# Gated block on eight cores: the sum of decayed keys is gathered on GpSimd and VectorE and summed by ones once, the suffix sum stays in its bank, the tile factors are spread earlier

### Which function is being tuned?

```python
h = rms_norm(x, g_pre[l]) * (1.0 + scale) + shift
proj = h @ w_in[l]
(p_in, p_gate, q, k, v, gla_gate, lr_f, lr_b, bg_pool, bg_gla) = jnp.split(proj, split_idx, axis=-1)
...
la_f = (jax.nn.log_sigmoid((lr_f @ gk_up_fwd[l] + gk_bias_fwd[l]).astype(jnp.float32)) / GLA_GATE_NORMALIZER).reshape(b, s, GLA_HEADS, GLA_HEAD_K)
...
k_end = k * jnp.exp(cum[:, :, -1:] - cum)
...
chunk_kv = jnp.einsum('bnjhd,bnjhv->nbhdv', k_end, v)
...
def step(state, inp):
    d, kv = inp
    return d[..., None] * state + kv, state
...
x = x + gate * rms_norm(out, g_post[l])
```

### Which lines change?

1. The product of kd with ones_r (slot 0 of every pair) is gone. GpSimd adds the two tiles of a pair into kd_pair; VectorE adds its forward share, GpSimd its backward share to slot 0 of m_sum. Behind the loop two float32 products with ones sum each over the tokens, and add_shift and spread_shift read the sums from PSUM. The far products of a pair are now 8 (KT) instead of 9 (CS).
2. The suffix sum is carried on in its PSUM bank: tile t adds `farther` times the log decays of tile t-1 to what the bank holds. Where a pair starts, ScalarE has multiplied the bank in place by 0 or 1 (V_KEEP), and GpSimd has done the same to the matrix (farther_kept). acc and its split are gone.
3. dec has two buffers instead of one.
4. TensorE spreads the factors of tile `it`+2 before the far products behind the keys; norm_xt of that tile moves from the start of the next iteration to before the sums of those products; ScalarE splits the low rank product of the next tile at the end of the iteration, behind the first of the shares.

```diff
@@ suffix(t), TensorE
-                pe.wait_ge(acc_ready, b + 1)
-                if t >= 1:
-                    pe.wait_ge(dec_ready, t)
                 bank = ps[:, S_BANK]
                 if s:
-                    pe.matmul(bank, farther_r[:, :], la_hi[0][:, :], start=False, stop=False, skip_group_check=True)
-                    pe.matmul(bank, farther_r[:, :], la_lo[0][:, :], start=False, stop=False, skip_group_check=True)
-                else:
-                    pe.matmul(bank, ones_r[:, :], acc_hi[:, :], start=True, stop=False)
-                    pe.matmul(bank, ones_r[:, :], acc_lo[:, :], start=False, stop=False)
+                    pe.wait_ge(dec_ready, t)
+                    rest = farther_r
+                elif t:
+                    pe.wait_ge(sum_kept, b)
+                    pe.wait_ge(farther_ready, b)
+                    rest = farther_kept
+                if t:
+                    pe.matmul(bank, rest[:, :], la_hi[1 - s][:, :], start=False, stop=False, skip_group_check=True)
+                    pe.matmul(bank, rest[:, :], la_lo[1 - s][:, :], start=False, stop=False, skip_group_check=True)
@@ far_product(n), TensorE
-                    if c == 0:
-                        pe.matmul(bank, ones_r[:, :], hi, start=(e == 0), stop=False)
-                        last = pe.matmul(bank, ones_r[:, :], lo, start=False, stop=(e == 1))
-                    else:
...
@@ the loop, TensorE
+                if it + 2 < FAR + 1:
+                    spread_rstd(it + 2)
                 for n in m_behind(it):
                     far_product(n)
-                if it + 2 < FAR + 1:
-                    spread_rstd(it + 2)
@@ behind channel_product("k", 0), TensorE
-                    pe.wait_ge(m_part_ready, CS * SLOTS)
+                    pe.wait_ge(m_part_ready, KT * SLOTS)
+                    pe.wait_ge(kd_fwd_added, SLOTS)
+                    pe.matmul(ps[:, KD_BANK[0]], ones[:, :], m_sum[0][:, 0, :], start=True, stop=True).then_inc(kd_summed, 1)
+                    pe.wait_ge(kd_bwd_step, 2 * SLOTS)
+                    pe.matmul(ps[:, KD_BANK[1]], ones[:, :], m_sum[1][:, 0, :], start=True, stop=True).then_inc(kd_summed, 1)
@@ decay(t), ScalarE
+                b, s = t // 2, t % 2
                 act.wait_ge(suffix_done, t + 1)
-                if t >= 1:
-                    act.wait_ge(kw_ready, t)
-                act.activation(dec[:, :], ps[:, S_BANK], ACT.Exp, scale=1.0 / NORMALIZER).then_inc(dec_ready, 1)
+                if t >= 2:
+                    act.wait_ge(kw_ready, t - 1)
+                    act.wait_ge(kd_paired, b)
+                act.activation(dec[s][:, :], ps[:, S_BANK], ACT.Exp, scale=1.0 / NORMALIZER).then_inc(dec_ready, 1)
+                if s and b + 1 < SLOTS:
+                    act.activation(ps[:, S_BANK], ps[:, S_BANK], ACT.Copy, scale=vecs[:, V_KEEP + b + 1:V_KEEP + b + 2]).then_inc(sum_kept, 1)
@@ the loop, ScalarE
-                if it < FAR:
-                    act.wait_ge(lr_done, it + 1)
-                    if it >= 1:
-                        act.wait_ge(z_done, it)
-                    act.activation(lr_split[:, :], ps[:, R_BANK, 0:P], ACT.Identity, bias=lr_shift[:, :]).then_inc(lr_hi_ready, 1)
+                if it == 0:
+                    low_rank_hi(0)
...
-                if it % 2 == 0 and it < FAR:
-
-                    b = it // 2
-                    if b >= 1:
-                        act.wait_ge(suffix_done, 2 * b)
-                    act.wait_ge(acc_summed, 3 * b + 1)
-                    act.activation(acc_hi[:, :], acc[:, :], ACT.Copy).then_inc(acc_hi_ready, 1)
...
+                if it + 1 < FAR and not m_behind(it):
+                    low_rank_hi(it + 1)
                 for i, n in enumerate(m_behind(it)):
                     bwd_share(n)
+                    if i == 0 and it + 1 < FAR:
+                        low_rank_hi(it + 1)
@@ stage KEYS, ScalarE
-                act.wait_ge(m_bwd_added, CS * SLOTS)
+                act.wait_ge(kd_summed, 2)
                 if c > 2:
                     act.wait_ge(m_full[1], c - 2)
-                act.activation(shift_part[c % 2][:, :], m_sum[1][:, 0, :], ACT.Copy, scale=h_shift[:, c - 1:c]).then_inc(shift_spread, 1)
-
+                act.activation(shift_part[c % 2][:, :], ps[:, KD_BANK[1]], ACT.Copy, scale=h_shift[:, c - 1:c]).then_inc(shift_spread, 1)
+
+            take("k", 0, k_own[:, 0:2, :], ACT.Copy)
+            split_gk(SLOTS + 1)
             spread_shift(1)
             spread_shift(2)
-            take("k", 0, k_own[:, 0:2, :], ACT.Copy)
-            split_gk(SLOTS + 1)
+            split_chunk(2)
             spread_shift(3)
-            split_chunk(2)
             spread_shift(4)
+            own_soft_plus(0)
             spread_shift(5)
-            own_soft_plus(0)
             spread_shift(6)
@@ the loop, VectorE
+            def add_kd_fwd(b):
+
+                dve.wait_ge(kd_paired, b + 1)
...
+                dve.scalar_tensor_tensor(m_sum[0][:, 0, :], kd_pair[:, :], vecs[:, V_FWD + b:V_FWD + b + 1],
+                                         m_sum[0][:, 0, :], ALU.mult, ALU.add).then_inc(kd_fwd_added, 1)
...
-                if 1 <= it and it + 1 < HALO_TILE - 1:
-                    norm_xt(it + 1)
...
+                if it % 2 and 3 <= it < FAR:
+                    add_kd_fwd((it - 3) // 2)
                 if 1 <= it < FAR:
                     split_kw(it - 1)
...
                     split_gk(it // 2 + 1)
+                if it + 2 <= FAR:
+                    norm_xt(it + 2)
...
                 for i, n in enumerate(behind):
                     fwd_share(n)
@@ stage KEYS, VectorE
-                dve.scalar_tensor_tensor(m_sum[0][:, c, :], m_sum[0][:, 0, :], h_shift[:, c - 1:c], m_sum[0][:, c, :],
+                dve.wait_ge(kd_summed, 2)
+                dve.scalar_tensor_tensor(m_sum[0][:, c, :], ps[:, KD_BANK[0]], h_shift[:, c - 1:c], m_sum[0][:, c, :],
                                          ALU.mult, ALU.add).then_inc(m_full[0], 1)
@@ the loop, GpSimd
+            def keep_farther(b):
...
+                pool.tensor_tensor(farther_kept[:, :], farther_r[:, :].bitcast(F32), vecs[:, V_KEEP + b:V_KEEP + b + 1].broadcast_to([P, P]),
+                                   ALU.mult).then_inc(farther_ready, 1)
+
+            def pair_kd(b):
+
+                pool.wait_ge(kd_ready, 2 * b + 2)
+                if b >= 1:
+                    pool.wait_ge(kd_fwd_added, b)
+                    pool.wait_ge(kd_bwd_step, 2 * b)
+                pool.tensor_tensor(kd_pair[:, :], dec[0][:, :], dec[1][:, :], ALU.add).then_inc(kd_paired, 1)
+
+            def add_kd_bwd(b):
...
+                pool.tensor_tensor(kd_bwd[:, :], kd_pair[:, :], vecs[:, V_BWD + b:V_BWD + b + 1].broadcast_to([P, DK]),
+                                   ALU.mult).then_inc(kd_bwd_step, 1)
+                pool.wait_ge(kd_bwd_step, 2 * b + 1)
+                pool.tensor_tensor(m_sum[1][:, 0, :], m_sum[1][:, 0, :], kd_bwd[:, :], ALU.add).then_inc(kd_bwd_step, 1)
...
-                    if it % 2 == 0:
-                        pool.wait_ge(acc_hi_ready, b + 1)
-                        pool.tensor_tensor(acc_lo[:, :], acc[:, :], acc_hi[:, :].bitcast(F32), ALU.subtract).then_inc(acc_ready, 1)
...
-                    pool.tensor_tensor(acc[:, :], acc[:, :], la[it % 2][:, :], ALU.add).then_inc(acc_summed, 1)
...
+                if it % 2 and it >= 3:
+                    add_kd_bwd((it - 3) // 2)
+                if it % 2 == 0 and 2 <= it <= FAR:
+                    pair_kd(it // 2 - 1)
+                if it % 2 and it < FAR - 1:
+                    keep_farther(it // 2 + 1)
```

More of the change, by code:

```diff
@@ L144, in build_program @@
     ones = buf("ones", [P, P], START, OUT)
-    ones_r = buf("ones_r", [P, P], START, OUT, F32R)
     later = buf("later", [P, P], START, OUT, I32)
@@ L211, in build_program @@
     la_lo = [a for a, _ in la_lo_place]
[L212 to L215, removed]
+    kd_pair = buf("kd_pair", [P, DK], START, TAIL)
+    dec_place = [place(f"dec{s}", [P, DK], START, TAIL) for s in range(2)]
+    dec = [a for a, _ in dec_place]
+    kd_bwd = buf("kd_bwd", [P, DK], START, TAIL)
+    farther_kept = buf("farther_kept", [P, P], START, TAIL, F32R)
     KW = 4
@@ L297, in build_program @@
     K_BANK, Z_BANK, S_BANK, M_BANK, R_BANK = (0, 1), 2, 3, (4, 5, 6), 7
-    LAST = CS * (SLOTS - 1)
-    LAST_BANKS = M_BANK + K_BANK + M_BANK + K_BANK[1:]
+    KD_BANK = M_BANK[1:]
+    LAST = KT * (SLOTS - 1)
+    LAST_BANKS = M_BANK + K_BANK + M_BANK
     def m_bank(n):
@@ L312, in build_program @@
     wk_hi_ready, wk_ready, wlr_multiplied, wlr_hi_ready, wlr_ready = sem("wk_hi_ready"), sem("wk_ready"), sem("wlr_multiplied"), sem("wlr_hi_ready"), sem("wlr_ready")
-    sums_cleared = sem("sums_cleared")
-    ada_step, ada_summed, ada_columns, ada_rowed, row_copied, shift_turned, scale_ready, tables_ready = (sem(n) for n in (
```

(112 more changed lines are left out.)

38 lines of the change are left out of this document (11 added, 27 removed).

### What did one profiled run look like?

One profiled execution on the slowest core, in us unless ns is written; L12 is line 12 of the kernel. 1 busy time (PEld: TensorE's weight loads), 2 busy tenths in 40 slices (PEclk: granted clock), 3 DMA queues, 4 the chain that ended last, 5 costly groups with the idle time before them and its releaser, 6 DMA issues.

```text
span 623.8 us, 10522 instructions; the slowest of 8 cores (614.1 to 623.8 us)
## 1 busy us (share of the span) xinstructions
PE 559.0 (90%) x3390; PEld 494.8 (79%) x3390; DVE 437.6 (70%) x581; ACT 327.9 (53%) x494; POOL 242.3 (39%) x167
## 2 busy tenths in 40 slices
PE   3689789999999999976877998998999997999993
PEld 0346668888878887755867998998999997999993
DVE  0566768788786878777899586566455689749762
ACT  2326746666666666554494741436566644433432
POOL 1005315554646556464580632286000346715000
PEclk9787978888888889989977998999999999999997
DMA  7994243424332433360423313352433565797501
GB/s 232 331 356 145 76 167 102 126 76 136 111 122 101 136 103 105 102 206 1 142 78 139 99 69 136 136 176 95 136 136 136 203 205 185 217 299 250 197 1 69
DMA packets 19686, 91.04 MB, mean 146 GB/s; under 512 B 3232, under 2 KB 3232, under 8 KB 12848
## 3 DMA queue, kind: packets, MB, share of 16 engines
q1 hardware_dynamic: 18768, 85.12, 40.8%
q0 software_dynamic: 576, 4.19, 2.1%
q10 hardware_dynamic: 288, 1.05, 0.6%
HBM read 89.30 MB, written 1.05 MB: 145 GB/s over the span
## 4 chain that ended last, share of the span: by engine, by line
PE 72%; DVE 11%; issue 5%; ACT 5%; DMA 5%; SPq 1%; DVEq 0%; ACTq 0%
PE ps L729 12%; PE ps L730 11%; PE ps L731 11%; PE ps L614 4%; PE ps L615 4%; PE ps L616 4%; PE ps L668 4%; DMA ada_w<-ada 4%; PE ps L669 4%; PE ps L670 4%; DVE w_lo L1353 3%; PE ps L604 2%; PE ps L583 1%; DVE m_sum L1498 1%; PE ps L829 1%
## 5 line engine op out<-in xcount | busy, mean ns | idle before, releaser
L1353 DVE TENSOR_TENSOR w_lo<-stage,w_hi 128x1024 fp32r<-128x1024 f32 x82 | 127.4, 1581 | 49.4 <-ACT w_hi L996 49.3
L996 ACT ACTIVATE w_hi<-stage 128x1024 fp32r<-128x1024 f32 x82 | 85.3, 1057 | 100.4 <-PE ps L731 90.7
L729 PE MATMUL ps<-h_own_hi,w_hi 128*128 128x256 f32 (+1 forms) x384 | 111.6, 291 | 8.0 <-DVE w_lo L1353 5.2
L1717 POOL TENSOR_TENSOR m_sum<-m_sum,m_part 128x512 f32<-128x512 f32 x63 | 84.2, 1345 | 75.0 <-ACT m_part L1005 74.6
L730 PE MATMUL ps<-h_own_lo,w_hi 128*128 128x256 f32 (+1 forms) x384 | 110.6, 288 | 0.0
L731 PE MATMUL ps<-h_own_hi,w_lo 128*128 128x256 f32 (+1 forms) x384 | 110.2, 287 | 0.0
L729 PEld LDWEIGHTS ps<-h_own_hi,w_hi 128*128 128x128 f32 x384 | 74.6, 194 | 9.0 <-issue 8.9
L731 PEld LDWEIGHTS ps<-h_own_hi,w_lo 128*128 128x128 f32 x384 | 74.6, 194 | 0.0
L730 PEld LDWEIGHTS ps<-h_own_lo,w_hi 128*128 128x128 f32 x384 | 74.2, 193 | 0.1
L1005 ACT ACTIVATE m_part<-ps,scale_bwd 128x512 f32<-128x512 f32 x56 | 38.1, 685 | 39.0 <-DVE m_sum L1366 35.5
L668 PE MATMUL ps<-kw_hi,xn_hi 128*128 128x512 f32 x112 | 48.9, 436 | 5.8 <-ACT m_part L1005 4.9
(11 more groups left out here) (261 smaller groups left out, 1444.3 us busy)
## 6 DMA issues: line engine op xcount, KB each, us to landing
stage<-chunks SPq DMA_DIRECT2D x41, 1024.0 KB, 5.5
xs<-xr SPq DMA_DIRECT2D x17, 512.0 KB, 5.9
ada_w<-ada SPq DMA_DIRECT2D x8, 1024.0 KB, 15.2
xt<-xt SPq DMA_DIRECT2D x16, 512.0 KB, 7.0
xr_s<-xr SPq DMA_DIRECT2D x13, 512.0 KB, 3.3
gate_w<-ada POOLq DMA_DIRECT2D x4, 1024.0 KB, 7.6
gk_in<-gk SPq DMA_DIRECT2D x9, 256.0 KB, 6.7
wk_in<-wk SPq DMA_DIRECT2D x4, 512.0 KB, 20.8
```

The source lines that it names most:

```text
L729: pe.matmul(bank, lhs[0], rhs[0], start=first, stop=False)
L996: act.activation(w_hi[n % 2][:, :, cols], stage[n % STAGES][:, :, cols], ACT.Copy).then_inc(chunk_hi, 1)
L1353: dve.tensor_tensor(w_lo[n % 2][:, :, cols], stage[n % STAGES][:, :, cols], w_hi[n % 2][:, :, cols].bitcast(F32), ALU.subtract).then_inc(c ...
L1717: pool.tensor_tensor(m_sum[1][:, c, :], m_sum[1][:, c, :], m_part[n % 2][:, :], ALU.add).then_inc(m_bwd_added, 1)
```

### How long did it take before?

| kernel before | |
|---|---|
| median of 3 runs | 620.13 us (617.68 to 628.31) |
| profiled execution, its own time | 625.38 us |
| its span on the slowest core (7) | 623.8 us |
| spans of the other cores | 614.1 to 621.8 us |
| TensorE, VectorE, ScalarE, GpSimd busy | 90%, 70%, 53%, 39% of the span |
| far tiles, 154.6 to 219.9 us: TensorE, VectorE busy; clock | 65.14, 51.57 of 65.30 us; 0.81 |
| end of the loop, 256 to 305 us: TensorE, VectorE busy; clock | 39.63, 37.79 of 49.00 us; 0.93 |
| stage KEYS and on, 305 to 345 us: TensorE, VectorE busy; clock | 30.20, 37.29 of 40.00 us; 0.83 |

### What was expected?

TensorE was taken to bound the far tiles. Terms of -7.2 (products), -0.5 (first tile's suffix sum), -3 (order), -1 (m_part) and +2.2 (float32 products) gave -9.5 us, so 611 us, range 604 to 618.

### What happened to the run time?

Change in run time: +1.4%.

The changed kernel takes 627.67 us (626.46 to 630.13, 4 runs), the kernel before on the same chip 619.67 us (617.68 to 628.31, 4 runs). The ratio is 1.0145 with a 95% interval of 1.010 to 1.019. On a second chip it came out as 1.0159 (1.010 to 1.022). So it is 1.5% slower.

A forecast was written before the change was run, and what follows sets the result against it.

The forecast's parts named there:

- TensorE sets the pace: Far tiles: TensorE busy without a gap from 90 to 154.6 us, VectorE 52.85 of 64.60 us; removed products count by spacing.
- 28 products less, 7.2 us: Far products: dropping the products with ones_r, four for each of seven pairs at 0.26 us, saves 7.2 us.
- Factors spread ahead, 3 us of gain: Loop: factors spread before far products, next tile scaled before their sums; saves 3 of 7.0 us waiting for lr_split.
- The wait for m_part, 1 us of gain: Far products: eight instead of nine in the last pair may spare one bank's handing back; 1 us of 4.9 us waited.
- Two float32 products of 512 columns, 1.1 us each: Added products, on the path because VectorE's own logits wait for them: a cost of 2.2 us together.
- the new work of GpSimd and ScalarE replaces more than it adds and stays in the shade: New work on GpSimd and ScalarE: hidden behind other work, so no time was counted for it in the sum.
- The strongest way to be slower: Pairing, kept sum and decays form a ring holding TensorE 1.5 us per pair; shift stage 3 us later: 621 us or more.

### Why was the prediction wrong?

Forecast were 611 us in a range of 604 to 618 us; measured were 627.67 us against 619.67 us before. **The main cause: GpSimd adds up the decayed keys kd at the very time at which VectorE splits keys and rows (kw_lo, la, xn_lo), and its reading of SBUF holds up VectorE's instructions there.** The stretch from the first to the last gate logits took 203.6 to 207.5 us on the eight cores of the changed kernel. With the same work on GpSimd begun only once VectorE had finished la_lo, it took 185.1 to 188.2 us on the same chip, and the kernel took 611.6 to 619.2 us instead of 631.1 to 647.9 us. With GpSimd's three instructions on kd replaced by fills with zeros, which write SBUF and read nothing, that stretch took 186.9 to 189.2 us.

The sum comes near. In the changed kernel the means of kw_lo, la, xn_lo and la_lo are 1353 + 1101 + 1793 + 781 = 5028 ns (core 0); with the sums begun later they are 780 + 678 + 1284 + 684 = 3426 ns (core 4). That is 1.6 us in each tile, 3.2 us in each pair. The distance between the gate logits of tiles 8 and 12, halved, is 32.9 us on the former and 29.2 us on the latter, 3.7 us apart.

Point by point:

- **"TensorE sets the pace."** This was read from the slowest core alone, whose granted clock in that stretch was 0.81. Six of the eight cores had 1.00 there; on core 0 TensorE was idle 6.7 us of 130 and VectorE busy 109.65 us, with a pair every 30.4 us. There VectorE's chain was close behind, and when it grew by 3.2 us in each pair, the loop grew.
- **28 products less, 7.2 us.** The products went, and at full clock the loop did become shorter by 7 to 8 us once the collision was out of the way (193.4 to 195.2 us before, 185.1 to 188.2 us with the sums begun later; the second figure holds the other parts of the change too, so the products' own share isn't shown). In the kernel as changed the gain went into TensorE's waits: 9.8 us for m_part and 5.5 us for xn_lo on core 0 from 115 to 245 us, against 2.9 us and none before:

```profile
PE ps L663 <- ACT m_part L1006: 9.8, 4, 2.9
PE ps L663 <- DVE xn_lo L1283: 5.5, 4, 2.0
```

- **Factors spread ahead, 3 us of gain.** Wrong in sign for the loop. Put alone into the kernel before, this order made the kernel 1.0% slower (ratio 1.005 to 1.015) and the loop 199.6 to 204.2 us long, against 193.4 to 195.2 us at full clock. With it undone in the changed kernel, the loop was 3 to 5 us shorter in the mean, and the kernel's ratio to the kernel before 0.9994 (0.9925 to 1.0063). The wait for lr_split did fall, from 7.0 to 5.0 us on the slowest cores, but norm_xt now stands ahead of the shares that give banks back, and h runs beside GpSimd's addition of m_part (1749 ns for 1216 ns).
- **The wait for m_part, 1 us of gain.** It fell from 4.9 to 4.1 us on the slowest core, but rose from 2.9 to 9.8 us on core 0, and new waits for xn_lo (6.1 us on the slowest core) came in: the product with ones, which needed only kd, had covered the end of xn_lo. These waits stay where nothing holds VectorE up: with the sums begun later they were 5.2 us (core 4, 115 to 245 us); with the order alone put into the kernel before, which keeps the product with ones, there were none (core 0).
- **Two float32 products of 512 columns, 1.1 us each.** The first took 0.86 us to the start of the second on core 0 (308.55 to 309.41 us, below), and the product behind the second is drawn from 309.87 us on, so the two took less than the 2.2 us counted; how much less, these rows do not settle. What the forecast left out is that VectorE's additions of the shift, now read from PSUM, fell from 1128 to 735 ns on the slowest cores, 3.1 us over eight. From the last gate logits to the end the changed kernel is 2.1 us faster in the mean.
- **The step that failed:** "the new work of GpSimd and ScalarE replaces more than it adds and stays in the shade". GpSimd's busy time did fall (242.3 to 233.1 us on the slowest cores). But what counted was what VectorE does beside it. The old acc work fell mostly on la_lo and gk_split (1144 and 1216 ns before, 781 and 684 ns after), for which no product waited on core 0 from 115 to 245 us; the new work falls on kw_lo, la and xn_lo, and the far products wait for xn_lo. A cost that the forecast put at nothing was worth 14 us of loop with the three instructions cut to one column (mean 188.9 us against 203.0 us, on different chips), and the kernel was 16.7 us above the forecast.
- The strongest way to be slower was given as a ring through pairing on GpSimd, the kept sum on ScalarE and the decays, at 621 us. Its own terms, 1.5 us in each of seven pairs and 3 us on top of 611 us, add up to some 624 us, and 627.67 us were measured. That it was slower is no merit of this ring: waiting for GpSimd's sums isn't what costs, since beginning them later made the kernel faster.

The two products of the changed kernel, timeline of TensorE, core 0:

```profile
308.55 1.02 PE L771 MATMUL ps<-m_sum,ones 128*128 128x512 f32 x2
309.41 1.02 PE L773 MATMUL ps<-m_sum,ones 128*128 128x512 f32 x2
```

One trap on the way: the chain of waits of the changed kernel gives 4% of the span to the load of gk_bias (slowest core), in pieces of 6 to 7 us. That load begins behind an xn_lo and lands about when VectorE comes to it. With the sums begun later the load still stands in that chain (four pieces of 5.8 to 6.3 us from 137 to 230 us on core 4), and the time is gone all the same.

What stays open is how the new order and the sums share the loss. Their costs don't add up: the order undone takes the ratio to about 1, the sums moved or thinned take it to 0.976 and 0.978. Whether the order should be undone beside the later sums wasn't tried. Nor were the kept suffix sum and the second buffer of dec tried by themselves.

### What carries over to other kernels?

Before work is moved to GpSimd, look in the timeline at what VectorE does at that moment, and put it beside instructions that read PSUM; a wait that makes it later can make the kernel faster. Read the pace of a loop on every core and at both clocks: what the slowest, throttled core shows as bound by TensorE can be all but bound by VectorE on the others. And a cheap product that needs less input than the rest may be what hides the wait for the input that the rest needs.

### What did the runs show of the hardware?

GpSimd's instructions that read SBUF held up VectorE's instructions with two inputs in SBUF that began behind them: la took 1.52 us instead of 0.68, kw_lo 1.79 us instead of 0.68, xn_lo 2.31 us instead of 1.28. They ended almost as if they had begun at the end of GpSimd's instruction: la 0.5 us and xn_lo 1.07 us behind it. Those with one input in PSUM kept their time (746 ns). This is what the Trainium skill states, "SBUF — State Buffer", section "Who interferes with whom": "A DVE instruction with two SBUF inputs contends with a GpSimd instruction that reads SBUF", and not with one that only writes. The trace agrees: with fills kw_lo took 783 ns, with sums 1353 ns. The same section of the Trainium skill says of `tensor_scalar`, in the modes that use both ports, that it contends with GpSimd at large; diag, a `tensor_scalar`, took 1043 ns in the mean with the fills and 789 ns without them, and 0.27 us where GpSimd was idle.

The delay works both ways: farther_kept on GpSimd took 1.38 us in the changed kernel, beside xn_lo, and 0.40 us where VectorE read PSUM beside it.
